# Hybrid decoder block on one core: low parts of all mixer panels by one engine, the experts written out, the router moved between output products

## The chip, the cores and the metric

The kernel runs on one core of a Trainium2 chip. The metric is the device time of one execution in microseconds (us); three runs of the kernel before gave 1209.8, 1211.57 and 1214.71 us, median 1211.57 us. Five engines work side by side, each with its own instruction stream: TensorE (PE: matrix products), VectorE (DVE), ScalarE (ACT), GpSimd (POOL) and SyncE (SP, which here only starts DMA transfers). They meet at semaphores: an instruction waits until a counter has reached a value.

## The reference

One decoder block over 16 meta tokens and 256 tokens of width 1024, in float32:

```python
h = concat([meta_tokens, x])                       # 272 tokens
proj = rms_norm(h, mix_norm_w) @ w_in              # 1024 -> z, xbc, dt, q, k, v, g_out, a_lr
# Mamba-2 heads: xbc = silu(causal conv of 4 taps); 16 heads, chunked scan
# GLA heads: decays log_sigmoid(a_lr @ w_decay_up + b_decay) / 16, 4 heads, chunks of 16
mixed = concat([rms_norm(y_ssd * silu(z)), rms_norm(o_gla) * silu(g_out)])
h = (h + mixed @ w_out)[16:]
t = rms_norm(h, ffn_norm_w)                        # 256 tokens
logits = t @ w_router + b_router                   # 32 experts, the best 4 of each token
for each token and chosen expert e:
    gate, up = split(t @ w_gate_up[e] + b_gate_up[e])
    gate, up = min(gate, 7), clip(up, -7, 7)
    y += softmax gate of e * (((up + 1) * gate * sigmoid(1.702 * gate)) @ w_down[e] + b_down[e])
out = rms_norm(h + y, final_norm_w)
```

The kernel reads the weights of all 32 experts.

## The kernel before, in words

**Mixer (about 15 to 203 us of the trace).** The columns of w_in are worked through as 44 panels of 128 columns, n = 8 to 51. To multiply in float32 precision with rounded operands, each panel and the tokens are split into a high part (`wh`, `uh`, rounded) and a low part (`wl`, `ul`, the rest), and PE sums three products for each 128 rows: wh uh, wh ul and wl uh (`split_mm`, L686 to L688), 24 products a panel. ACT makes wh in two halves (L1116). The low part's first half is DVE's (`low_half` of DVE, L1443), the second POOL's (L630); the four panels in `WHOLE` (38 to 41) have both halves made by DVE in one operation (`low_whole`, L1451). There are three buffers of wh and wl (`SPLITS`), so panel n+3 is split once panel n is multiplied. Around the panels, in the order in which the code is written, stand the convolution (`conv` on DVE, L1482, panels 8 to 19), the GLA decays (a scan on DVE, L1540; Exp on ACT, L1210 and L1211; `remaining_decay` on DVE), `xs_rows` (PE turns the convolved rows, L741; DVE scales them, L1567), the Mamba heads (`head_step`, panels 21 to 35) and the GLA scores (panels 36 to 39).

**Output projection (203 to 248 us).** 16 panels of w_out, k = 0 to 15, each times two tiles of 128 tokens and two halves of 512 columns. POOL still makes the second half of each low part here, and `ml`, the low part of the mixed tokens (L649).

**Router (248 to 262 us).** DVE weighs the rows (`weigh`, L1757), PE turns them (`turn_rows`, L893), DVE or ACT copies them to `xnT`, PE makes the logits (L900), three products that nobody reads (L937), then DVE picks the four experts, PE ranks the tokens (L941 to L945) and gathers the first expert's rows (L951).

**Experts (262 to 1201 us).** Each expert's weights come in six chunks of 2 MB: four of gate/up (i = 0 to 3, L977) and two of down (i = 4, 5, L1055). Ten slots hold chunks (`NSLOT`); chunk c of all 192 goes to slot c mod 10. The first ten loads are started during the mixer; each of the other 182 is started by SP when PE has used the chunk before it in its slot (`next_fill`, L571). PE, per expert: chunk 1 of gate/up, the sum of the expert before (`combine`, L969), chunks 2 and 3, the gathering of the next expert's rows (L960), both chunks of down (L1055), the bias (L986) and chunk 0 of the next expert. PE's code is a loop of six turns of five experts, and then two experts:

```python
with pe.Fori(0, TURNS) as r:
    for j in range(TURN):
        one_expert(r * TURN + j, 0, lambda i: chunk_ready(r, j, i), False)
for j in range(NE - TURN * TURNS):
    ...
```

DVE and ACT run a loop of one expert a turn, SP one of 30 loads a turn.

## Time and profile before

| | |
|---|---|
| runs, median of 3 | 1211.57 us |
| the profiled execution, its own time | 1212.84 us |
| its span, first to last instruction | 1211.1 us |
| mean granted clock of PE over the span | 0.982 |
| bytes moved by DMA | 440.89 MB |
| instructions | 17738 |
| PE busy | 95% |

The span is the profiler's; 1.7 us of the execution's own time lie outside it. A share of busy time is a mean over stages: the 40 slices of the page, each about 30 us, tell the mixer (the first seven) from the experts (from the tenth on). A matmul's end in the trace is modelled, so neighbours overlap a little; the starts are what to compare. A matrix product of float32 is shown as two records, so "x16" of L977 is 8 products.

### The profile page before, as it was taken

To read this page: it belongs to the slowest core of one execution; us is meant where nothing else is said; L and a number is where in the kernel's file an instruction comes from. 1 tells how busy PE (TensorE), PEld (TensorE's weight loads), DVE (VectorE), ACT (ScalarE), POOL (GpSimd) and SP (SyncE) were. 2 spreads that over 40 slices of the span, in tenths; PEclk is the share of its full clock that TensorE was granted. 3 is DMA by queue.
4 is the path that set the end of the run, shared out by engine and by line. 5 is a ranking of instruction groups with operands and counts; after the bars stand their busy time and mean duration, and the time that the engine had idled before them with its cause. 6 is when DMAs were issued, how large, how long until landed. Compare 5 with 4: busy or idle time off the path is not lost.

```text
span 1211.1 us, 17738 instructions
## 1 busy us (share of the span) xinstructions
PE 1145.2 (95%) x7198; PEld 536.9 (44%) x7198; DVE 347.3 (29%) x848; ACT 231.5 (19%) x475; POOL 93.8 (8%) x98
## 2 busy tenths in 40 slices
PE   6989999999999899998999989999799997999996
PEld 6989788863333233332333323333233332333332
DVE  6877866642112011210221102111111111111112
ACT  5755556630001000100100000000000000000002
POOL 3323025700000000000000000000000000000000
PEclk9999999989999899999999989999999998999999
DMA  9444259679999999999999999999999999999960
GB/s 314 164 139 140 71 206 354 263 290 404 428 429 427 424 410 429 427 429 425 428 425 428 427 412 416 429 428 426 426 418 429 427 428 413 417 429 426 429 294 36
DMA packets 46372, 440.89 MB, mean 364 GB/s; under 512 B 7050, under 2 KB 7124, under 8 KB 21716
## 3 DMA queue, kind: packets, MB, share of 16 engines
q1 hardware_dynamic: 45988, 438.74, 87.5%
q8 instruction: 70, 1.15, 0.4%
q0 software_dynamic: 304, 0.92, 0.2%
q14 instruction: 10, 0.08, 0.0%
HBM read 438.60 MB, written 1.05 MB: 363 GB/s over the span
## 4 chain that ended last, share of the span: by engine, by line
PE 84%; DVE 7%; issue 4%; ACT 4%; DMA 0%; POOL 0%; SPq 0%; ACTq 0%; DVEq 0%; POOLq 0%
PE bank L977 34%; PE bank L1055 19%; PE bank L969 5%; PE bank L686 4%; PE bank L688 4%; PE bank L687 4%; PE bank L986 3%; PE bank L993 3%; DVE u_tmp L1843 2%; PE bank L1045 2%; PE bank L960 2%; ACT u_tmp L1322 2%; DVE u_tmp L1848 1%; DVE u_tmp L1852 1%; DVE u_tmp L1845 1%
## 5 line engine op out<-in xcount | busy, mean ns | idle before, releaser
L977 PE MATMUL bank<-early,reg_s 128*64 128x512 f32 x832 | 203.5, 624 | 27.9 <-issue 27.3
L1843 DVE TENSOR_SCALAR u_tmp<-bank 128x512 f32<-128x512 f32 x32 | 22.1, 691 | 689.7 <-PE bank L977 689.7
L977 PE MATMUL bank<-ring,reg_s 128*64 128x512 f32 x800 | 177.2, 595 | 0.0
L977 PEld LDWEIGHTS bank<-early,reg_s 128*64 128x64 f32 x832 | 60.2, 141 | 166.1 <-issue 166.0
L1116 ACT ACTIVATE reg_s<-bank 128x128 f32<-128x128 f32 (+8 forms) x144 | 57.3, 421 | 347.9 <-PE bank L1055 245.9
L1322 ACT ACTIVATE u_tmp<-u_tmp 128x512 f32<-128x512 f32 x32 | 20.2, 630 | 530.4 <-DVE u_tmp L1843 530.4
L977 PEld LDWEIGHTS bank<-ring,reg_s 128*64 128x64 f32 x800 | 55.2, 137 | 119.6 <-issue 119.6
L686 PE MATMUL bank<-uh,wh 128*128 128x272 f32 (+1 forms) x352 | 105.0, 298 | 0.4 <-DVE reg_c L1482 0.4
L688 PE MATMUL bank<-uh,wl 128*128 128x272 f32 (+1 forms) x352 | 101.0, 287 | 0.0
L687 PE MATMUL bank<-ul,wh 128*128 128x272 f32 (+1 forms) x352 | 100.9, 287 | 0.0
L977 PE MATMUL bank<-last_slots,reg_s 128*64 128x512 f32 x416 | 92.1, 595 | 0.0
L1055 PE MATMUL bank<-ring,reg_s 128*64 128x512 f32 x416 | 92.1, 595 | 0.0
L1055 PE MATMUL bank<-early,reg_s 128*64 128x512 f32 x416 | 92.1, 595 | 0.0
L630 POOL TENSOR_TENSOR wl<-ring,wh 128x512 fp32r<-128x512 f32 x56 | 73.9, 1319 | 141.5 <-DVE wl L1443 124.3
L1116 ACT ACTIVATE wh<-ring 128x512 fp32r<-128x512 f32 x120 | 69.8, 622 | 17.5 <-PE bank L688 15.8
L686 PEld LDWEIGHTS bank<-uh,wh 128*128 128x128 f32 x352 | 67.5, 192 | 1.6 <-issue 0.8
L687 PEld LDWEIGHTS bank<-ul,wh 128*128 128x128 f32 x352 | 67.2, 191 | 0.0
L688 PEld LDWEIGHTS bank<-uh,wl 128*128 128x128 f32 x352 | 67.0, 190 | 0.0
L969 PE MATMUL bank<-reg_s 64*128 64x512 f32 x264 | 65.7, 616 | 0.7 <-ACT reg_s L1116 0.7
L1443 DVE TENSOR_TENSOR wl<-ring,wh 128x512 fp32r<-128x512 f32 x56 | 50.1, 894 | 32.8 <-ACT wh L1116 32.6
L1055 PEld LDWEIGHTS bank<-ring,reg_s 128*64 128x64 f32 x416 | 28.7, 137 | 62.5 <-issue 62.5
L1055 PEld LDWEIGHTS bank<-early,reg_s 128*64 128x64 f32 x416 | 28.7, 137 | 62.5 <-issue 62.5
(278 smaller groups left out, 1204.2 us busy)
## 6 DMA issues: line engine op xcount, KB each, us to landing
early<-in_w_gate_up_dram SPq DMA_DIRECT2D x52, 2048.0 KB, 14.2
ring<-in_w_gate_up_dram SPq DMA_DIRECT2D x50, 2048.0 KB, 14.5
ring<-in_w_down_dram SPq DMA_DIRECT2D x26, 2048.0 KB, 14.0
last_slots<-in_w_gate_up_dram SPq DMA_DIRECT2D x26, 2048.0 KB, 15.2
early<-in_w_down_dram SPq DMA_DIRECT2D x26, 2048.0 KB, 14.3
last_slots<-in_w_down_dram SPq DMA_DIRECT2D x12, 2048.0 KB, 16.0
ring<-in_w_in_dram SPq DMA_DIRECT2D x11, 2048.0 KB, 8.0
ring<-in_w_out_dram SPq DMA_DIRECT2D x4, 2048.0 KB, 8.5
```

Of the source, the lines that this page charges most:

```text
L630: g.tensor_tensor(halves(wl, b)[1], panel_halves(n)[1], halves(wh, b)[1].bitcast(F32), ALU.subtract).then_inc(wl_g, 1)
L686: mm(o, w0, u0, start=first, stop=False, skip_group_check=unchecked)
L687: mm(o, w0, u1, start=False, stop=False, skip_group_check=unchecked)
L688: return mm(o, w1, u0, start=False, stop=final, skip_group_check=unchecked)
L969: last = mm(bk[4 + 2 * t + half][:, :], gT[r:r + SLOTS, t * P:(t + 1) * P], yS[r:r + SLOTS, :], start=False, stop=False, skip_group_check= ...
L977: last = mm(bk[up][half * SLOTS:(half + 1) * SLOTS, :], xg[:, k, :], w[:, k % 2, up * D + half * 512:up * D + (half + 1) * 512], start=Fal ...
L986: mm(bk[up][half * SLOTS:(half + 1) * SLOTS, :], esel[NE * up:NE * (up + 1), :], bgu[NE * up:NE * (up + 1), half * 512:(half + 1) * 512], ...
L1055: last = mm(bk[2][half * SLOTS:(half + 1) * SLOTS, :], actT[:, j, i - 4, :], w[:, j, half * 512:(half + 1) * 512], start=False, stop=(i == ...
L1116: return a.activation(out, in_, ACT.Copy)
L1322: a.activation(sigS, gateS, ACT.Sigmoid, scale=ALPHA).then_inc(sig_a, 1)
L1443: v.tensor_tensor(halves(wl, b)[0], panel_halves(n)[0], halves(wh, b)[0].bitcast(F32), ALU.subtract).then_inc(wl_v, 1)
L1843: v.tensor_scalar(by_hidden_tile(gateS), hidden_rows(bk[0][:, :]), LIMIT, None, ALU.min).then_inc(clip_v, 1)
```

## The change

- `WHOLE` goes from the four panels 38 to 41 to all 44 mixer panels, 8 to 51: DVE makes each low part in one operation of 128x1024, POOL none of them. The panels of w_out stay as they were.
- PE's experts are written out: 32 copies of `one_expert` with constants in place of the loop. DVE, ACT and SP keep their loops.
- The last three panels of w_out are ordered by token tile, and the turning of rows and the logits of the first tile stand between the last products of the second. The filler products at the router's end are four of 256 columns, where three of 416 were.
- The first chunk's two halves are released one by one (`first_half_t`, then `used`), and SP loads the slot's next chunk as two halves; the gathering of the first expert's other rows stands between the two.
- The GLA scan on DVE goes behind the copies of `cb`, ACT's Exp behind the high halves of panel 22, `xs_rows` ahead of the query products, `remaining_decay` from panel 21 to 22.
- PE runs 16 filler products before its first input and 6 before the first split product.

```diff
-WHOLE = range(38, 42)
+WHOLE = range(8, 52)
...
+            e, i = NSLOT // CHUNKS, NSLOT % CHUNKS
+            for half, freed_by in enumerate((first_half_t, used)):
+                sp.wait_ge(freed_by, 1)
+                rows = slice(2 * half, 2 * half + 2)
+                sp.dma_start(slots[0].rearrange("p (k n) -> p k n", k=4)[:, rows, :],
+                             chunk_source(e, i).rearrange("p (k n) -> p k n", k=4)[:, rows, :]).then_inc(landed[0], 16)
             with sp.Fori(0, TURNS) as r:
-                for q in range(CHUNKS * TURN):
+                for q in range(1, CHUNKS * TURN + 1):
                     next_fill(r, q)
-            for q in range(CHUNKS * NE - NSLOT - CHUNKS * TURN * TURNS):
+            for q in range(1, CHUNKS * NE - NSLOT - CHUNKS * TURN * TURNS):
                 next_fill(TURNS, q)
...
+            def keep_busy(times):
+                for _ in range(times):
+                    mm(bk[7][:, 0:P], ident[:, :], ident[:, :], start=True, stop=True)
+            keep_busy(16)
...
+            keep_busy(6)
             pe.wait_ge(low_v, 5)
...
+            def out_rows(k, t, half):
                 n = NPJ + k
                 b = n % SPLITS
                 pe.wait_ge(ml_g, k + 1)
-                order = [(half, t) for half in range(2) for t in range(2)] if k < 15 else [(half, t) for t in range(2) for half in range(2)]
-                for i, (half, t) in enumerate(order):
-                    if k == 15 and i == 3:
-                        turn_rows(0)
-                    pe.wait_ge(*((wl_v, n - FIRST + 1), (wl_g, upper_halves(n)))[half])
-                    cols, toks = slice(half * 512, (half + 1) * 512), slice(t * P, (t + 1) * P)
-                    last = split_mm(bk[4 + 2 * t + half][:, :], (mh[:, k % 8, toks], ml[:, k % 8, toks]),
-                                    (wh[:, b, cols], wl[:, b, cols]), False, False, True)
-                    if k < 15 and i == 1:
-                        last.then_inc(half_t, 1)
-                    if k == 15 and i < 3:
+                pe.wait_ge(*((wl_v, n - FIRST + 1), (wl_g, upper_halves(n)))[half])
+                cols, toks = slice(half * 512, (half + 1) * 512), slice(t * P, (t + 1) * P)
+                return split_mm(bk[4 + 2 * t + half][:, :], (mh[:, k % 8, toks], ml[:, k % 8, toks]),
+                                (wh[:, b, cols], wl[:, b, cols]), False, False, True)
+            for k in range(13):
+                for half in range(2):
+                    for t in range(2):
+                        last = out_rows(k, t, half)
+                    last.then_inc((half_t, wo_t)[half], 1)
+            for k in range(13, 16):
+                for half in range(2):
+                    last = out_rows(k, 0, half)
+                    if k == 15:
                         last.then_inc(tile_t, 1)
-                    if i == 3:
-                        last.then_inc(wo_t, 1)
+            for k in range(13, 16):
+                last = out_rows(k, 1, 0)
+            last.then_inc(tile_t, 1)
+            turn_rows(0)
+            out_rows(13, 1, 1).then_inc(wo_t, 1)
             turn_rows(1)
-            turn_rows(2)
+            out_rows(14, 1, 1).then_inc(wo_t, 1)
             pe.wait_ge(router_in, 32)
             logits(0, 0)
+            out_rows(15, 1, 1).then_inc(wo_t, 1)
+            logits(0, 1)
+            turn_rows(2)
             turn_rows(3)
-            logits(0, 1)
             logits(1, 0)
             logits(1, 1).then_inc(lg_t, 1)
-            for i in range(3):
-                mm(bk[1][:, 0:PACK], ident[:, :], minmask[:, :], start=True, stop=True)
+            for i in range(4):
+                mm(bk[1][:, 0:SEQ], ident[:, :], minmask[:, 0:SEQ], start=True, stop=True)
...
-                gate_up_chunk(chunk, 0)
-                first_gather(range(4, KC)).then_inc(gath_t, 1)
+                w = chunk.rearrange("p (k n) -> p k n", k=2)
+                for k in range(2):
+                    for up in range(2):
+                        last = gate_up(k, w, up)
+                    last.then_inc((first_half_t, used)[k], 1)
+                    if k == 0:
+                        first_gather(range(4, KC)).then_inc(gath_t, 1)
             def last_sum(p):
...
             first_experts(0, chunk_ready(0, 0, 0))
-            with pe.Fori(0, TURNS) as r:
-                for j in range(TURN):
-                    one_expert(r * TURN + j, 0, lambda i: chunk_ready(r, j, i), False)
-            for j in range(NE - TURN * TURNS):
-                e = TURN * TURNS + j
-                one_expert(e, 0, lambda i: chunk_ready(TURNS, j, i), e == NE - 1)
+            for e in range(NE):
+                one_expert(e, 0, lambda i: chunk_ready(e // TURN, e % TURN, i), e == NE - 1)
...
-            act.wait_ge(dec_v, 7)
-            a.activation(gb, ga, ACT.Exp, scale=1.0 / TAU).then_inc(dec_a, 1)
-            a.activation(gc, ga, ACT.Exp, scale=-1.0 / TAU).then_inc(dec_a, 1)
             for n in range(QQ, NPJ):
                 if n not in GLA_STEPS:
                     high_halves(n + 2)
+                if n == QQ:
+                    act.wait_ge(dec_v, 7)
+                    a.activation(gb, ga, ACT.Exp, scale=1.0 / TAU).then_inc(dec_a, 1)
+                    a.activation(gc, ga, ACT.Exp, scale=-1.0 / TAU).then_inc(dec_a, 1)
...
             def low_half(n):
+                if n in WHOLE:
+                    return low_whole(n)
...
-            dve.wait_ge(dec_v, 6)
-            v.tensor_tensor_scan(ga, resets, gc, 0.0, ALU.mult, ALU.add).then_inc(dec_v, 1)
             next_low(18)
             conv(19)
             for g in range(2):
                 dve.wait_ge(cb_t, g + 1)
                 v.tensor_copy(cb[:, g, :], bk[4 + g][:, 0:PACK]).then_inc(cb_v, 1)
+            dve.wait_ge(dec_v, 6)
+            v.tensor_tensor_scan(ga, resets, gc, 0.0, ALU.mult, ALU.add).then_inc(dec_v, 1)
...
+                if n in (20, 21):
+                    for g in range(3 * (n - 20), 3 * (n - 19)):
+                        xs_rows(g)
                 if QQ <= n < KK:
                     h = n - QQ
                     dve.wait_ge(pj_full, full(n))
...
             weigh(0)
             weigh(1)
+            weigh(2)
             turned(0)
-            weigh(2)
+            mean_of(0)
+            rstd_of(0)
             weigh(3)
-            mean_of(0)
             turned(2)
-            rstd_of(0)
             turned(3)
             mean_of(1)
             rstd_of(1)
```

On PE, between the fifth and the sixth expert, the rows before are these (L1055 chunks 4 and 5 of the fifth expert, L986 the bias, L977 gate/up, L969 the sum; the branch is the loop's):

```order
L1055 MATMUL bank<-last_slots,reg_s 64x512 x16
L1060 REGISTER_ALU
L986 MATMUL bank<-reg_m,reg_s 64x512 x4
L1000 REGISTER_ALU
L977 MATMUL bank<-early,reg_s 64x512 x8
L1093 REGISTER_ALU
L1093 COMPARE_AND_BRANCH
```

And now, at the same place (L1083, L1011, L1002 and L994 are the same lines under their new numbers):

```order
L1083 MATMUL bank<-last_slots,reg_s 64x512 x16
L1011 MATMUL bank<-reg_m,reg_s 64x512 x4
L1002 MATMUL bank<-early,reg_s 64x512 x16
L994 MATMUL bank<-reg_s 128x512 x4
L1002 MATMUL bank<-early,reg_s 64x512 x16
L1061 MATMUL bank<-ident,reg_s 128x128 x2
```

The branch and the register work are gone; chunk 0 of the sixth expert runs on into its chunk 1.

On PE, at the end of the output projection, the rows before are these (L686 to L688 a product of w_out, L893 `turn_rows`, L900 the logits, L937 the filler):

```order
L893 MATMUL bank<-ident,reg_m 128x128 x4
L686 MATMUL bank<-wh,uh 128x512
L687 MATMUL bank<-wl,uh 128x512
L688 MATMUL bank<-wh,ul 128x512
L893 MATMUL bank<-ident,reg_m 128x128 x8
L900 MATMUL bank<-u_tmp,xnT 128x32 x4
L893 MATMUL bank<-ident,reg_m 128x128 x4
L900 MATMUL bank<-u_tmp,xnT 128x32 x12
L937 MATMUL bank<-tables,ident 128x416 x3
```

And now (L704 to L706 the product, L912 `turn_rows`, L919 the logits, L962 the filler):

```order
L912 MATMUL bank<-ident,reg_m 128x128 x4
L704 MATMUL bank<-wh,uh 128x512
L705 MATMUL bank<-wl,uh 128x512
L706 MATMUL bank<-wh,ul 128x512
L919 MATMUL bank<-u_tmp,xnT 128x32 x4
L704 MATMUL bank<-wh,uh 128x512
L705 MATMUL bank<-wl,uh 128x512
L706 MATMUL bank<-wh,ul 128x512
L919 MATMUL bank<-u_tmp,xnT 128x32 x4
L912 MATMUL bank<-ident,reg_m 128x128 x8
L919 MATMUL bank<-u_tmp,xnT 128x32 x8
L962 MATMUL bank<-tables,ident 128x256 x4
```

Behind the last product stood three turnings and all four parts of the logits; now it is two turnings and three parts, and the filler has 1024 columns for 1248.

On DVE, at panels 18 to 20 of the mixer, the rows before are these (L1482 the convolution, L1540 the scan, L1443 a half low part, L1545 the copies of `cb`, L1567 `xs_rows`, L1666 a query product):

```order
L1540 SCALAR_TENSOR_TENSOR reg_a<-reg_s,reg_a 128x1088
L1443 TENSOR_TENSOR wl<-ring,wh 128x512
L1482 SCALAR_TENSOR_TENSOR reg_c<-bank,par,reg_c 128x271
L1482 SCALAR_TENSOR_TENSOR reg_c<-bank,par,reg_c 128x270
L1482 SCALAR_TENSOR_TENSOR reg_c<-bank,par,reg_c 128x269
L1545 COPY reg_s<-bank 128x416 x2
L1443 TENSOR_TENSOR wl<-ring,wh 128x512
L1666 SCALAR_TENSOR_TENSOR reg_q<-bank,reg_m 128x256
L1567 TENSOR_TENSOR reg_x<-bank,tables 128x512 x3
```

And now (L1484, L1515, L1576, L1578, L1600 and L1702 in their place):

```order
L1484 TENSOR_TENSOR wl<-ring,wh 128x1024
L1515 SCALAR_TENSOR_TENSOR reg_c<-bank,par,reg_c 128x271
L1515 SCALAR_TENSOR_TENSOR reg_c<-bank,par,reg_c 128x270
L1515 SCALAR_TENSOR_TENSOR reg_c<-bank,par,reg_c 128x269
L1576 COPY reg_s<-bank 128x416 x2
L1578 SCALAR_TENSOR_TENSOR reg_a<-reg_s,reg_a 128x1088
L1484 TENSOR_TENSOR wl<-ring,wh 128x1024
L1600 TENSOR_TENSOR reg_x<-bank,tables 128x512 x3
L1702 SCALAR_TENSOR_TENSOR reg_q<-bank,reg_m 128x256
```

The scan moved behind the copies of `cb`, the scaling of the rows ahead of the query product, and every low part is twice as wide.

## Rows read from the trace of the kernel before

**Rows 1.** The page: the DMA share and rate in 40 slices.
```profile
DMA  9444259679999999999999999999999999999960
GB/s 314 164 139 140 71 206 354 263 290 404 428 429 427 424 410 429 427 429 425 428 425 428 427 412 416 429 428 426 426 418 429 427 428 413 417 429 426 429 294 36
```

**Rows 2.** The chain that ended last (start us, us, what): experts and the end.
```profile
284.69 7.02 PE bank L1055 x32
...
368.22 7.02 PE bank L1055 x32
...
396.07 7.02 PE bank L1055 x32
...
407.69 2.94 issue
...
414.29 1.97 issue
...
433.66 7.02 PE bank L1055 x32
...
1183.40 5.33 PE bank L977 x24
...
1193.66 7.04 PE bank L1055 x32
```

**Rows 3.** PE's waits (line, for whom: us in total, times, longest).
```profile
PE bank L977 <- issue: 27.3, 10, 3.6
PE bank L1045 <- DVE u_tmp L1852: 13.3, 32, 1.1
...
PE bank L741 <- DVE reg_s L1545: 1.8, 1, 1.8
PE bank L751 <- DVE reg_r L1562: 1.7, 1, 1.7
...
PE bank L977 <- ACT reg_s L1116: 0.7, 1, 0.7
```

**Rows 4.** Five stretches: us, busy of each engine, PE's clock, DMA share, GB/s.
```profile
45.00:50.00 5.00, 5.00 (x43) 4.82 (x42) 4.89 (x9) 3.57 (x5) 2.10 (x2) 1.00 0.30 69
85.00:90.00 5.00, 5.00 (x46) 4.58 (x44) 4.33 (x12) 2.32 (x5) 2.48 (x2) 1.00 1.00 381
470.00:555.00 85.00, 83.82 (x520) 30.11 (x518) 14.03 (x39) 6.81 (x15) 0.00 (x0) 1.00 1.01 427
410.00:415.00 5.00, 3.67 (x6) 0.76 (x6) 0.00 (x0) 0.00 (x0) 0.00 (x0) 0.50 1.04 436
1172.00:1174.00 2.00, 2.00 (x16) 0.49 (x12) 0.00 (x0) 0.50 (x1) 0.00 (x0) 1.00 0.17 66
```

**Rows 5.** SP's refills: the third and fourth, and issue to landing of all.
```profile
277.59 3.75 SPq L571 DMA_DIRECT2D early<-in_w_gate_up_dram  x2
...
DMA to landing us min/median/max: 8.0/14.9/20.5
```

**Rows 6.** The low parts: DVE's halves and whole panels (ns min/median/max).
```profile
L1443 DVE TENSOR_TENSOR wl<-ring,wh x56: 654/693/1631, 16.1 to 238.7; 128x512 fp32r<-128x512 f32 x56
L1451 DVE TENSOR_TENSOR wl<-ring,wh x4: 1218/1218/1219, 134.7 to 154.7; 128x1024 fp32r<-128x1024 f32 x4
```

**Rows 7.** Timeline of PE at its start.
```profile
14.78 0.59 PE L686 MATMUL bank<-uh,wsm_parts 128*128 128x272 f32 x1 [1.73 <-DVE ul L1416]
20.39 0.38 PE L699 MATMUL bank<-ident,reg_v 128*128 128x128 f32 x1
```

**Rows 8.** Timeline of the router: POOL's last `ml`, PE's filler and rank, DVE's choice.
```profile
242.36 0.74 POOL L649 TENSOR_TENSOR ul<-reg_m,uh 128x256 fp32r<-128x256 f32 x1
...
253.66 4.51 PE L937 MATMUL bank<-tables,ident 128*128 128x416 f32 x6
257.96 0.23 PE L941 MATMUL bank<-sq,u_tmp 128*128 128x32 bf16 x1
...
255.78 0.59 DVE L1791 TENSOR_REDUCE sq<-reg_m 128x64 bf16<-128x256 f32 x1
```

More of the change, by code:

```diff
@@ L153, in hybrid_moe_kernel @@
         uh = over("uh", [P, KC, T], F32R, u_at)
-        xnT = over("xnT", [P, KC, SEQ], F32, u_at)
+        xnT = over("xnT", [P, 2, KC, P], F32, u_at)
         tmp = u_tmp[:, KC * T:].rearrange("p (a n) -> p a n", a=2)
@@ L360, in hybrid_moe_kernel @@
         first_t = sem("first_t")
+        first_half_t = sem("first_half_t")
         xg_rest = sem("xg_rest")
@@ L455, in in_first_sweep, with landed_count @@
             return c % NSLOT, c // NSLOT + 1
+        def landed_count(slot, fill):
+            return 16 * fill + (16 if slot == 0 and fill >= 2 else 0)
         def first_sweep_fills(slot):
@@ L899, in logits @@
                 for k in range(4 * part, 4 * part + 4):
-                    last = mm(bk[0][:, t * NE:(t + 1) * NE], xnT[:, k, t * P:(t + 1) * P], wr[:, k, :],
+                    last = mm(bk[0][:, t * NE:(t + 1) * NE], xnT[:, t, k, :], wr[:, k, :],
                               start=(k == 0), stop=(k == KC - 1))
                 return last
-            for k in range(16):
+            def out_rows(k, t, half):
                 n = NPJ + k
@@ L997, in chunk_ready @@
             def chunk_ready(r, j, i):
-                slot, fill = in_first_sweep(CHUNKS * j + i)
-                pe.wait_ge(landed[slot], r * (16 * CHUNKS * TURN // NSLOT) + 16 * fill)
+                c = CHUNKS * j + i
+                if isinstance(r, int):
+                    c += r * CHUNKS * TURN
+                slot, fill = in_first_sweep(c)
+                pe.wait_ge(landed[slot], landed_count(slot, fill))
                 return slots[slot]
             def chunk_again(p, e, i):
-                pe.wait_ge(landed[i], e * 16 + (p * NE * 16 + 16 * (first_sweep_fills(i) - NE + 1)))
+                pe.wait_ge(landed[i], e * 16 + (p * NE * 16 + landed_count(i, first_sweep_fills(i)) + 16 * (1 - NE)))
                 return slots[i]
@@ L1221, in _ @@
                     copy(by_query[:, j % 2, 0:(j + 1) * CH], bk[2 + j % 2][:, 0:(j + 1) * CH]).then_inc(byq_a, 1)
-                if n == 22:
+                if n == 23:
                     act.wait_ge(dec_v, 9)
@@ L1280, in turned @@
                 act.wait_ge(xt_t, 2)
-                copy(xnT[:, 4:8, 0:P], bk[1][:, :].rearrange("p (k n) -> p k n", k=4)).then_inc(xt_a, 1)
+                copy(xnT[:, 0, 4:8, :], bk[1][:, :].rearrange("p (k n) -> p k n", k=4)).then_inc(xt_a, 1)
             def take_root(t):
@@ L1448, in low_whole @@
                 dve.wait_ge(wh_a, 2 * m + 2)
-                dve.wait_ge(pj_full, full(n - SPLITS))
+                if m >= SPLITS:
+                    dve.wait_ge(pj_full, full(n - SPLITS))
                 slot = ring[:, (m // 4) % MRING, :].rearrange("p (k c) -> p k c", k=KC)
@@ L1673, in _ @@
                     v.tensor_tensor(ga[:, h * T:(h + 1) * T], bk[n % 2][:, 0:T], ga[:, h * T:(h + 1) * T], ALU.mult).then_inc(pj_v, 1)
-                if n in (20, 21):
-                    for g in range(3 * (n - 20), 3 * (n - 19)):
-                        xs_rows(g)
-                if n == 21:
+                if n == 22:
                     remaining_decay()
@@ L1738, in turned @@
                 dve.wait_ge(xt_t, i + 1)
-                v.tensor_copy(xnT[:, 4 * half:4 * half + 4, t * P:(t + 1) * P],
+                v.tensor_copy(xnT[:, t, 4 * half:4 * half + 4, :],
                               bk[i][:, :].rearrange("p (k n) -> p k n", k=4)).then_inc(xt_v, 1)
```

## The prediction

> **What bounds the kernel now.** I read the slices of the page first. From the eleventh slice on the DMA engines are full, at 410 to 429 GB/s in each slice until the transfers end [rows 1]. PE is as good as full there too, so the page leaves open which of the two sets the pace. The chain of waits tells: it runs through PE from 284.69 us to 1200.70 us, and the starts of L1055, once an expert, give the period. Inside the loop that is 396.07 - 368.22 = 27.85 us; at one place the next start comes 433.66 - 396.07 = 37.59 us later, with two idle times of 2.94 and 1.97 us in it that are put down to no releaser ("issue") [rows 2]. PE has ten such idle times in the whole trace, 27.3 us together, and no wait for a chunk [rows 3]. Ten is two for each of the five branches back of a loop of six turns. All together: from 284.69 to 1193.66 lie 31 periods, 908.97 us; 31 x 27.85 = 863.35; so the five seams cost 45.6 us, 9.1 each. The idle part of the one shown is 4.91 of 9.74 us; the rest is PE at half speed behind it (granted clock 0.50 from 410 to 415 us [rows 4]: 1.2 of 2.4 GHz).
>
> Then the stream. A chunk is 2.097 MB. In a long stretch without a seam the DMA gives 427 GB/s at a share of 1.01 [rows 4], so 4.91 us a chunk and 29.5 us an expert. Between seams PE takes an expert in 27.85 us, 1.6 us less than the stream needs to replace it. PE lives off its ten slots, and the seams let the stream catch up: issue to landing swings between 8.0 and 20.5 us [rows 5], where one chunk alone takes 4.91. The reader is to see both limits at once: without seams PE would outrun a stream that is already full.
>
> How much of the lead is left at the end? The last landing is at about 1172.5 us (share 0.17 from 1172 to 1174, 66 GB/s [rows 4], which is 0.13 MB). PE ends L1055 at 1193.66 + 7.04 = 1200.70 [rows 2], 28.2 us later. Those are chunks that lie in SBUF and wait for PE.
>
> **The change, part by part.**
>
> *Experts written out.* Five seams go, 45.6 us of PE. The stream allows less.
> First, the lead at the end is used up. A PE that is always held by the stream starts chunk 3 of the last expert as it lands. Chunk 2's 16 records and half of chunk 3's are the 5.33 us from 1183.40, so chunk 3 began at about 1183.40 + 5.33 x 2/3 = 1186.95, and from there to the end of chunk 5 it took 13.75 us [rows 2]. Chunk 5 lands two intervals, 9.82 us, after chunk 3, so PE ends 13.75 - 9.82 = 3.9 us after the last landing (from chunk 5 alone it is 3.5). 28.2 becomes 3.9: **-24.3 us**.
> Second, the stream itself lost time behind the seams. SP issued the third refill at 277.59 [rows 5]; from there to 1172.5 are 894.9 us for 180 chunks, and 180 x 4.91 = 884. Of the 10.9 us, a transfer's latency and some instruction fetches remain; behind a seam, when PE frees slots late, the queue runs short (slices of 410 to 418 in [rows 1]). I take **-8 us**, bounds 0 and -10.9.
> DVE, ACT and SP keep their loops. I cost that at nothing: SP's loads have at least 8 us of queue ahead of them [rows 5].
>
> For the rate itself there is a ceiling. The Trainium skill (DMA: Bandwidth & Descriptors, Bandwidth) puts the fabric at 435.2 GB/s; a chunk would take 4.82 us by it and the 180 chunks 867 us, 17 less than I count, so the sum by it would be 1160 us. The trace has no long stretch above 429, so I stay at 427.
>
> *Router and first expert.* The filler L937 held PE until the rank began at 257.96 us, though the choice was made at 255.78 + 0.59 = 256.37 [rows 8]. With 1024 columns for 1248 it takes 3.7 us instead of 4.5 at the same clock, so 0.8 us go at least, 1.6 at most. Ahead of it, one turning and one part of the logits moved to before the last product, where they still cost PE their time; they only take DVE's and ACT's answers off the path. Against it: tile 0 now wants panel 15 some 2.8 us after panel 13 starts, not 5.6, and POOL's last `ml` ends at 242.36 + 0.74 = 243.1 [rows 8], about 0.6 us too late. I take -1.3, bounds 0 and -2.5. In the first expert the gathering of the other rows lies between the halves of chunk 0, so PE's 0.7 us wait for ACT's copy [rows 3] goes, and the load of its first half is issued before its second half is used. Chunk 0's second half is released later than now, which gives some back. I take -1.2, bounds 0 and -2. Both bring the stream's start forward: **-2.5 us**.
>
> *Mixer.* The 24 products ahead of the first panel take 20.39 - 14.78 = 5.61 us [rows 7]; in the mixer PE starts 43 records in 5 us [rows 4], 2.8 us for 24. Fillers on an otherwise idle PE should bring that pace: up to -2.8. The price is on DVE: a whole low part takes 1.218 us where a half takes 0.693 [rows 6], 0.53 more on 40 panels, 21 us of DVE. It is hidden where DVE has room. At 85 to 90 us it is busy 4.33 of 5; 46 records are 1.5 panels (24 and about 7 of the heads each), which add 0.8, so it is full there, and its lead of a panel has to cover the rest. At 45 to 50 it is busy 4.89 of 5 [rows 4], so 0.53 a panel doesn't fit. About six panels are like that: +3 us, which eats the start's gain. Behind every low part wait the convolution and the freeing of PE's bank on DVE's queue, and ACT's taps behind those. The moved scan takes 2.4 us of DVE out of the way of the `cb` copies, for which PE waited 1.8 us (L741); the wait of 1.7 us at L751 comes after the scan as well as before [rows 3], so I count only 1 us of the 3.5. Sum **-1 us**, bounds -5 (all gains) and +8 (15 panels of 0.53 on the path). POOL gets idle; nobody waits for it in the mixer.
>
> Sum on the profiled execution's own time, 1212.84 us (span 1211.1 and 1.7 around it; 1.3 above the runs' median of 1211.57): 1212.84 - 24.3 - 8 - 2.5 - 1 = **1177 us**. A difference under 0.5%, 6 us, is what a measurement of this kernel can't tell from none.
>
> **The rivals.**
>
> *PE stays the bound.* If the stream gives more than 427 when its queue is long, all 45.6 us come: 1212.84 - 45.6 - 3.5 = 1164. For: single stretches of 436 [rows 4]. Against: 429 in no slice exceeded, with three transfers or more queued.
>
> *The stream gets slower.* With nine loads queued instead of three, or all PE code fetched beside them, it might hold only 417 GB/s, as in the lowest slices [rows 1]: 5.03 us a chunk, 180 x 0.12 = 21 us more: 1198. Against: those slices lie behind seams, and issue to landing of 20.5 us already is a queue of four.
>
> *PE's clock falls at each wait for a chunk.* In about the last eight experts PE waits some 1.6 us each. A fall costs 9.74 - 4.91 = 4.8 us [rows 2]; once PE is that far behind, it has no wait for three experts, and the stream runs on into free slots, so it costs the end one fall: 1182. The 32 waits of PE for DVE of up to 1.1 us [rows 3] left the clock at 1.00 over 470 to 555 us [rows 4], which speaks against it. The Trainium skill (TensorE: Matmul & The Clock Gate, HAM oscillation) tells of a kernel whose every tile ended in a DMA wait that lowered the clock anew; for this kernel that rule gives the 1182 above.
>
> *Slower: the written-out code starves PE.* The same instructions must still come, now without a pause, over full DMA engines. If PE idled for them half a seam's idle time, 2.46 us, in each expert: 31 x 2.46 = 76, so 1177 is out of reach and PE alone gives 1212.84 - 49.1 + 76 = 1240. It turns slower than before from 49.1 / 31 = 1.6 us an expert. Against: the body of five experts is straight code already, and all ten idle times lie at its seams [rows 3].
>
> *The seams aren't the branch's.* If PE waits there for something that comes every 30 chunks, they stay, and only 3.5 us go: 1209.
>
> **How the numbers follow.** The forecast has 0.67 (its own range 1170 to 1187, from the bounds of the stream and the mixer), PE as the bound 0.08, a slower stream 0.12, the clock 0.06, starving 0.04, seams that stay 0.03. 1165 to 1194 leaves out the last two, about half of the slower stream and most of the PE bound. Faster by over 0.5% (under 1205.5): 0.92; within: 0.04; slower: 0.04.
>
> **What would show it.** Right: no idle "issue" at L977 in the experts; L1055 starts 27.85 us apart for some 20 experts and then about 29.5; waits of PE on the chunks' loads only in the last ten; issue to landing rising past 30 us; the last landing near 1162 and the end of L1055 about 4 us behind it. The mixer: the wait at L741 gone, that at L751 (under its new line) still there, DVE over 90% busy from 30 to 60 us. The router: the rank starts with the choice and not with the filler's end. Wrong: idle times spread over the experts, a DMA rate away from 427 with a share of 1.0, or a first L1055 more than 5 us from 281 us.

## The result, and the profile after

The changed kernel takes 1194.96 us (median of 4 runs, 1194.7 to 1197.29) against 1211.61 us of the kernel before (4 runs): a ratio of 0.9864, 95% interval 0.984 to 0.9888. The forecast was 1177, so 18 us of the gain are missing. The profiled execution's span went from 1211.1 to 1193.0 us.

The page after, its slices and queues (q8 is the queue that fetches instructions: packets, MB, share of 16 engines):

```profile
DMA  9443228879999999999999999999999999999993
GB/s 311 175 141 125 88 107 351 307 256 352 428 428 428 426 428 427 427 427 427 428 428 427 427 427 426 428 428 427 427 428 426 429 428 426 427 428 426 428 427 166
q8 instruction: 59, 0.97, 0.3%
```

The low slices of [rows 1] (410 to 418) are gone. PE's waits after (line, for whom: us in total, times, longest):

```profile
PE bank L1002 <- DMA early<-in_w_gate_up_dram: 7.5, 11, 1.1
PE bank L1002 <- DMA ring<-in_w_gate_up_dram: 5.8, 10, 1.1
PE bank L782 <- DVE sq L1621: 3.8, 2, 3.6
PE bank L704 <- DVE reg_q L1702: 2.9, 2, 2.1
PE bank L1002 <- DMA last_slots<-in_w_gate_up_dram: 2.7, 5, 0.6
...
PE bank L770 <- DVE reg_r L1595: 1.4, 1, 1.4
```

The ten waits of [rows 3] without a releaser are gone too, and 26 waits for chunks of weights (16.0 us) have come. The chain of waits in the experts (start us, us, what) shows the change-over, from PE's period (792.84 - 764.99 = 27.85) to the stream's ((879.45 - 820.72) / 2 = 29.37):

```profile
764.99 7.02 PE bank L1083 x32
...
792.84 7.02 PE bank L1083 x32
...
820.72 7.04 PE bank L1083 x32
...
827.91 43.99 DMA last_slots<-in_w_gate_up_dram
...
879.45 7.04 PE bank L1083 x32
```

So the experts did what was forecast. What didn't fit lies at both ends. The first L1083 starts at 291.64, not near 281: the first w_out product starts at 212.11 for 203.17, so the mixer is **8.94 us longer**, and router and first expert give back 2.0. And the stream doesn't end sharply (us, busy of each engine, PE's clock, DMA share, GB/s):

```profile
1168.00:1170.00 2.00, 1.45 (x8) 0.48 (x8) 0.00 (x0) 0.00 (x0) 0.00 (x0) 1.00 0.63 270
1170.00:1172.00 2.00, 2.00 (x12) 0.57 (x8) 0.69 (x1) 0.58 (x1) 0.00 (x0) 1.00 0.50 213
1172.00:1174.00 2.00, 0.91 (x6) 0.37 (x4) 1.92 (x5) 0.43 (x2) 0.00 (x0) 1.00 0.52 221
1174.00:1176.00 2.00, 2.00 (x10) 0.62 (x11) 0.87 (x3) 0.00 (x0) 0.00 (x0) 1.00 0.44 188
```

For some 9 us at the end only about half of the 16 DMA engines still have work. A chunk lands in 16 parts; in the trace's landing records eight of the last chunk's parts are there by 1170.5, and the other eight come between 1176.3 and 1178.4. SP's last two loads, after and before (start of the first and the last, then us from issue to landing):

```profile
L576 SPq DMA_DIRECT2D early<-in_w_down_dram x2: 333/772/1212, 1127.7 to 1131.8; - x2
DMA to landing us min/median/max: 45.8/46.2/46.6
```

```profile
L571 SPq DMA_DIRECT2D early<-in_w_down_dram x2: 339/340/342, 1150.2 to 1153.7; - x2
DMA to landing us min/median/max: 18.9/19.6/20.3
```

So the last chunk lands at 1131.8 + 46.6 = 1178.4, and before at 1153.7 + 20.3 = 1174.0. The end of L1083, 1175.60 + 7.04 = 1182.64, lies 4.2 us behind that (the lag, from here on); before it was 1200.70 - 1174.0 = 26.7. The spans add up: +8.94 (mixer) - 2.0 (router, first expert) - 2.5 (third refill to last landing, 896.4 to 893.9) - 22.5 (lag) = -18.1.

### The profile page after: what moved, and what is told of

Read it like the earlier page. It is cut to its first block, busy times and chain, and to the rows that moved or that the text cites. A ratio compares the mean times of both kernels' runs of the same rounds, so it can differ in the third digit from the quotient of the medians.

```text
span 1193.0 us, 17677 instructions
## 1 busy us (share of the span) xinstructions
PE 1135.5 (95%) x7244; PEld 537.9 (45%) x7244; DVE 361.8 (30%) x848; ACT 231.0 (19%) x475; POOL 41.6 (3%) x58
## 4 chain that ended last, share of the span: by engine, by line
PE 55%; DMA 23%; DVE 10%; ACT 5%; issue 4%; POOL 2%; SPq 0%; DVEq 0%; POOLq 0%; ACTq 0%
PE bank L1002 22%; PE bank L1083 15%; DMA early<-in_w_gate_up_dram 8%; DMA last_slots<-in_w_gate_up_dram 8%; DMA ring<-in_w_gate_up_dram 7%; PE bank L994 3%; PE bank L1018 2%; PE bank L704 2%; POOL wl L642 2%; PE bank L1011 2%; PE bank L706 2%; PE bank L705 2%; DVE u_tmp L1876 2%; ACT wh L1145 2%; PE bank L1073 2%
## 5 line engine op out<-in xcount | busy, mean ns | idle before, releaser
L1002 PE MATMUL bank<-early,reg_s 128*64 128x512 f32 x832 | 186.7, 596 | 7.5 <-DMA early<-in_w_gate_up_dram 7.5
L1002 PE MATMUL bank<-ring,reg_s 128*64 128x512 f32 x800 | 179.2, 596 | 5.8 <-DMA ring<-in_w_gate_up_dram 5.8
L1002 PEld LDWEIGHTS bank<-early,reg_s 128*64 128x64 f32 x832 | 57.5, 137 | 132.7 <-issue 120.2
L1002 PEld LDWEIGHTS bank<-ring,reg_s 128*64 128x64 f32 x800 | 55.6, 137 | 127.1 <-issue 117.7
L704 PE MATMUL bank<-uh,wh 128*128 128x272 f32 (+1 forms) x352 | 105.9, 301 | 5.6 <-DVE reg_q L1702 2.9
L706 PE MATMUL bank<-uh,wl 128*128 128x272 f32 (+1 forms) x352 | 101.3, 288 | 0.0
L1002 PE MATMUL bank<-last_slots,reg_s 128*64 128x512 f32 x416 | 93.2, 596 | 2.7 <-DMA last_slots<-in_w_gate_up_dram 2.7
L1083 PE MATMUL bank<-ring,reg_s 128*64 128x512 f32 x416 | 92.1, 595 | 0.0
L1083 PE MATMUL bank<-early,reg_s 128*64 128x512 f32 x416 | 92.1, 595 | 0.0
L704 PEld LDWEIGHTS bank<-uh,wh 128*128 128x128 f32 x352 | 67.6, 192 | 8.6 <-DVE reg_q L1702 3.4
L706 PEld LDWEIGHTS bank<-uh,wl 128*128 128x128 f32 x352 | 67.3, 191 | 0.0
L994 PE MATMUL bank<-reg_s 64*128 64x512 f32 x264 | 65.6, 615 | 0.7 <-ACT reg_s L1145 0.7
L1484 DVE TENSOR_TENSOR wl<-ring,wh 128x1024 fp32r<-128x1024 f32 x44 | 53.6, 1221 | 28.5 <-ACT wh L1145 28.4
L1002 PEld LDWEIGHTS bank<-last_slots,reg_s 128*64 128x64 f32 x416 | 28.7, 137 | 66.0 <-issue 59.4
L1083 PEld LDWEIGHTS bank<-ring,reg_s 128*64 128x64 f32 x416 | 28.7, 137 | 62.5 <-issue 62.5
L1083 PEld LDWEIGHTS bank<-early,reg_s 128*64 128x64 f32 x416 | 28.7, 137 | 62.5 <-issue 62.2
## 6 DMA issues: line engine op xcount, KB each, us to landing
early<-in_w_gate_up_dram SPq DMA_DIRECT2D x52, 2048.0 KB, 33.1
last_slots<-in_w_down_dram SPq DMA_DIRECT2D x12, 2048.0 KB, 37.4
```

Source lines behind the costliest of these rows:

```text
L704: mm(o, w0, u0, start=first, stop=False, skip_group_check=unchecked)
L706: return mm(o, w1, u0, start=False, stop=final, skip_group_check=unchecked)
L994: last = mm(bk[4 + 2 * t + half][:, :], gT[r:r + SLOTS, t * P:(t + 1) * P], yS[r:r + SLOTS, :], start=False, stop=False, skip_group_check= ...
L1002: last = mm(bk[up][half * SLOTS:(half + 1) * SLOTS, :], xg[:, k, :], w[:, k % 2, up * D + half * 512:up * D + (half + 1) * 512], start=Fal ...
L1083: last = mm(bk[2][half * SLOTS:(half + 1) * SLOTS, :], actT[:, j, i - 4, :], w[:, j, half * 512:(half + 1) * 512], start=False, stop=(i == ...
L1484: v.tensor_tensor(wl[:, b, :].rearrange("p (k c) -> p k c", k=KC), slot[:, :, (m % 4) * P:(m % 4 + 1) * P], wh[:, b, :].rearrange("p (k c) ...
```

## The experiments

**1. The low parts in halves by DVE and POOL again.**

```diff
-WHOLE = range(8, 52)
+WHOLE = range(38, 42)
```

> The changed kernel with POOL again making the second half of each low part in panels 8 to 37 and 42 to 51. Theory (the whole low part on DVE is what costs the mixer its time; the other edits of the mixer gain): panel 51 then starts about 6 us before its time in the kernel before, 15 us earlier than in the changed kernel, and the time is 1178 to 1182 us. Rival (the moved decays cost the time at panels 24 to 26, the low parts little): panel 51 stays later than before and the time is 1188 to 1194 us.

Measured: 1181.37 us, ratio 0.9731 [0.971, 0.9751], span 1179.7; panel 51 starts 4.34 us earlier than before, 13.3 earlier than in the changed kernel. All of the mixer's loss is the whole low parts; the change's other parts gain 4.34 us there.

**2. The decays back in their old places** (DVE's scan ahead of the `cb` copies, ACT's two Exp ahead of panel 22, `xs_rows` and `remaining_decay` as before).

> The changed kernel with the scan, ACT's Exp, the scaling of the rows and the remaining decay back where they were before. Theory (low parts cost, moved decays gain): the 4 us gained at panels 20 to 23 go and nothing comes back behind them, 1197 to 1200 us. Rival (the moved decays hold up panels 24 to 26): those 5 us come back, 1189 to 1192 us.

Measured: 1199.36 us, ratio 0.9875 [0.9855, 0.9894]; panel 51 starts 13.90 us later than before. The moved decays gain 5 us beside the whole low parts.

**3. Where the whole low part is expensive.** In panels 21 to 35 DVE makes it behind the heads' work instead of ahead of it:

```diff
-                if n not in GLA_STEPS:
+                if n not in GLA_STEPS and n not in HEAD_STEPS:
                     low_half(n + 2)
...
+                if n in HEAD_STEPS:
+                    low_half(n + 2)
```

> The changed kernel with one thing altered: in panels 21 to 35 DVE makes the low part of panel n+2 behind the Mamba step and not ahead of it; DVE's work stays the same. Theory (a round trip: ACT's second half, DVE's whole low part, DVE's seg, ACT's Exp, and again, longer than PE's panel): the chain is cut, most of the 13 us lost from panel 23 to panel 37 come back, 1182 to 1186 us, and DVE's busy time stays at 362 us. Rival (DVE has not enough time for the wider operations): nothing changes, 1193 to 1196 us.

Measured: 1187.92 us, ratio 0.9791 [0.9762, 0.982], above the 1182 to 1186 expected. The runs spread from 1183.49 to 1191.36: the two shorter have a mean granted clock of 0.998 and 0.996, the two longer 0.991 and 0.990; what lowered it I didn't find. The profiled one is that of 1183.49, and its panel 51 starts 1.77 us earlier than before. The same 44 whole parts, so as many microseconds of DVE, now cost 10.7 us less there, and 7.0 us by the medians: most of the price is in the order, not in the load.

**4. The low parts whole from panel 22 on only.**

```diff
-WHOLE = range(8, 52)
+WHOLE = range(22, 52)
```

> The changed kernel with the low parts of panels 8 to 21 made in halves by DVE and POOL as before, those of panels 22 to 51 whole by DVE. Round-trip theory (price in the heads' panels 24 to 37 from the ACT-DVE-ACT circle, about 13 us; conv panels about 2.7 us): panel 51 starts 2 to 3 us earlier than in the changed kernel, about 206 us, and the time is 1195 - 2.7 = about 1192 us. Rival, that the whole form costs because DVE's load has no slack left from the conv panels on and the delay of 13 us is built up there: panel 51 starts about 10 us earlier, and the time is about 1185 us.

Measured: 1194.79 us, ratio 0.9822 [0.9783, 0.9861]; panel 51 starts only 0.65 us earlier than in the changed kernel, less than the theory's 2 to 3, and far from the rival's 10. It is also less than the same mixer varies by: panel 51 starts at 208.60 in the changed kernel, at 210.19 in experiment 5 and at 209.72 in experiment 6. In panels 14 to 18 the shift against before does grow by 2.4 us, but later waits swallow most of it. So the heads' panels are where it costs.

**5. The stream alone?** One line more, so that 31 of 32 sums aren't made:

```diff
-                combine()
+                if not isinstance(p, int):
+                    combine()
```

> The changed kernel with the PE products that add an expert's rows to the output left out for 31 of the 32 experts, so that the output holds the last expert's share alone; the weights are streamed as they were. Theory, that in the experts' second half the stream sets the time: PE has some 2 us less per expert, the wait for chunks sets in within the first few experts, the lag of PE at the end shrinks from 6.2 us to about 3 to 4 us, and the span is 1193 - 2 to 3 = about 1190 us (the stream's own 427 GB/s from 285 us on does not change). Rival, that PE is still the bound: the span falls by the products left out, 31 x about 2 us, to about 1130 us.

Measured: 1194.38 us (one run), span 1192.7; PE is busy 1081 us where it was 1135.5, and waits 69 us for chunks. The stream sets the end, and 54 us of PE's work less change nothing there, not even the lag: 1175.22 + 7.04 - 1178.0 = 4.3 us for 4.2. The theory had wanted 2 to 3 us off it.

**6. PE's loop of five experts back in the changed kernel.**

```diff
-            for e in range(NE):
-                one_expert(e, 0, lambda i: chunk_ready(e // TURN, e % TURN, i), e == NE - 1)
+            with pe.Fori(0, TURNS) as r:
+                for j in range(TURN):
+                    one_expert(r * TURN + j, 0, lambda i: chunk_ready(r, j, i), False)
+            ...
```

> The changed kernel with PE's loop of five experts put back. Theory (the five seams stop PE; the written-out code made the stream the bound): ten idle times at the seams, PE's first down product at about 264 us as now, 45.6 us of seams, 1217 to 1221 us. Rival (the time of the experts is the stream's either way, and the seams never counted): 1194 to 1198 us.

Measured: 1197.58 us, ratio 0.9872 [0.9846, 0.9898]. Here my theory fell: the same branch costs 4.3 us a time on the mean, not 9.1. The chain through the first one (start us, us, what):

```profile
404.11 7.02 PE bank L1086 x32
411.13 1.02 PE bank L1011 x8
412.14 3.58 PE bank L1002 x16
415.73 2.80 issue
418.53 5.35 PE bank L1002 x16
...
436.68 3.58 PE bank L1086 x15
```

One idle time of 2.80, where [rows 2] had two. From 404.11 to 436.68 are 32.57 us, 4.7 more than a period. Something else of the change makes a branch cheaper. The instruction queue showed 70 packets before, 71 here, 59 written out. A new theory: it hangs on where the loop's code lies in PE's program, and the 22 filler products ahead of the mixer had moved it.

**7. The kernel before with the 22 fillers, and the loop put back without them.**

```diff
+            keep_busy(16)
...
+            keep_busy(6)
```

> The kernel before with one addition: the 22 filler products of the changed kernel's start (16 ahead of the input's turns, 6 ahead of the small weights). The loop of experts stays. Theory A, that the size of a seam hangs on where the loop's first instructions lie in PE's program (the fillers, with the other edits, pushed them along): the seams change from 9.1 us with two issue waits each to some other size; if they become those of the run with the loop put back (one wait, about 4.4 us each), 1212.8 - 2.2 (start) - 5 x 4.7 = about 1187 us. Theory B, that it hangs on how the stream and PE stand to each other at the seam: seams stay at 9.1 us with two waits (10 issue waits or so), and the kernel gives about 1210.5 us.

> The changed kernel with PE's loop of five experts put back, as in the earlier run (1197.6 us, seams of 4.3 us with one issue wait each), and now without the 22 filler products at the start. Theory A, place of the loop's first instructions in PE's program: the seams change; if they go back to 9.1 us with two waits each, 1197.6 + 2.2 (start) + 5 x 4.7 = about 1223 us, and the waits L1002 <- issue number ten or so. Theory B, how the stream and PE stand to each other: seams stay at 4.3 us with one wait, and the kernel gives about 1200 us.

Measured: the kernel before with the fillers 1186.52 us, ratio 0.976 [0.9722, 0.9799], seams of 3.1 to 5.0 us with one idle time each. The loop put back without fillers 1190.11 us, ratio 0.9789 [0.9751, 0.9827]: **no seam at all**, 27.85 us from one L1084 to the next through the first four branches, the stream's 29.37 at the fifth, and 26 instruction packets for 70. The first is the number of theory A. In the second the seams changed as A wanted, but the other way: they didn't grow, they vanished. Theory B falls in both. There is a place where the loop costs nothing.

**8. The kernel before, moved.** Products of 8 columns as padding, while PE waits for its input. By a count of the built program (two instructions a product, a weight load and a multiply, and four where it is float32, as its two records show) the loop moves by about 52; in the traces 5527 PE instructions stand ahead of the first branch for 5476:

```diff
             pe.wait_ge(consts, 4)
+            for _ in range(13):
+                mm(bk[7][:, 0:8], ident[:, :], ident[:, 0:8], start=True, stop=True)
             for i in range(5):
```

> The kernel before with 13 products of 8 columns put ahead of the input's turns, where PE waits for its input anyway; nothing else is changed. They push the loop of experts along in PE's program by some 52 instructions, to about the place (up to whole blocks of 256) that it had in the run without fillers, where the loop had no issue wait at all. Theory A, that the place alone decides whether the loop's code is fetched again at each turn: no issue wait at L977's place, experts 27.84 us apart through the branches, the instruction queue at about 26 packets instead of 70, the stream as the bound from about the 22nd expert on, and about 1180 us (1187.0 of the run without fillers, less 8 us for the earlier first expert). Theory B, that the place doesn't decide and the fillers at the start help by something else: the seams of 9 us stay, with 70 packets, and the kernel gives 1210 to 1213 us.

Measured: **1177.83 us**, ratio 0.9697 [0.9673, 0.9721], span 1176.3. Nothing of the change is in it. Its page, the waits of PE, the chain through the first branch, and a stretch of the router:

```profile
q8 instruction: 26, 0.43, 0.1%
```

```profile
PE bank L979 <- DMA ring<-in_w_gate_up_dram: 3.8, 7, 0.5
PE bank L979 <- DMA early<-in_w_gate_up_dram: 3.8, 7, 0.6
PE bank L979 <- DMA last_slots<-in_w_gate_up_dram: 2.2, 4, 0.5
```

```profile
393.51 7.02 PE bank L1057 x32
...
421.36 7.02 PE bank L1057 x32
```

```profile
254.00:258.00 4.00, 3.61 (x24) 1.66 (x22) 3.42 (x18) 1.85 (x4) 0.00 (x0) 1.00 1.00 426
```

From the fifth to the sixth expert now 27.85 us, where [rows 2] had 37.59. The mixer stands as before (panel 51 +0.12 us). The first expert comes 2.6 us earlier because the router's filler and what follows it ran in the trace of before at half the clock, and here at the full one (the filler 4.51 us in [rows 8], 2.34 here):

```profile
254.00:258.00 4.00, 4.00 (x7) 1.68 (x7) 2.28 (x12) 1.50 (x3) 0.00 (x0) 0.50 0.99 422
```

That row is of the kernel before. What lowered the clock in it I didn't follow up, so 2.6 us of this run's gain aren't shown to come from the loop's place.

**9. All together: the loop at that place, with the halves by POOL; then with the fillers, and padding by a whole block.**

> The changed kernel with PE's loop put back, without the fillers (loop at the place with no issue waits), and with the low parts made in halves by DVE and POOL as before. Theory (the loop's place, the round trip of the whole low parts, and a stream that instruction fetches hold back, each apart and adding up): no issue wait, 26 instruction packets, panel 51 about 11 us earlier than in the run without fillers, a tail of the stream of about 3 us, and 1190.1 - 13 = about 1177 us. Rival, that written-out code feeds PE better than the loop at its best place: not under the 1181.4 us of the written-out kernel with the halves back.

> The same with the 22 fillers back and 42 products of 8 columns ahead of them, so that the loop lies 255 instructions further along than in the kernel without fillers, that is, at the same place within a block of 256 but for one instruction. Theory: no issue wait, 26 packets or one more, the start's 2.2 us won, and about 1175 us, the fastest of all. Rival, that the place counts from something other than blocks of 256: seams of 4 to 9 us with issue waits are back, 70 packets, and 1181 us or more.

> The kernel with the loop and the halves back (1177.0 us), with four filler products of 512 columns at the start (three ahead of the input's turns, one ahead of the small weights) in place of none: the start gets the changed kernel's 2.2 us back, and the loop lies only some 15 instructions further along than at its place without issue waits. Theory, that a shift of so little leaves the loop resident: no issue wait, 26 instruction packets, and 1175 us. Other outcome, that the good place is narrower than that: issue waits at the loop's branches and 70 packets again, some 22 us of PE's time in five seams and a longer tail of the stream, 1180 us or more.

Measured: the first 1177.01 us, ratio 0.9692 [0.9668, 0.9715], no seam, 26 packets: 4.4 us under the written-out kernel with halves (1181.37), though its first down product comes 3.0 us later (281.33 to 278.29). The second, 255 instructions further on: 1191.03 us, ratio 0.9804 [0.9781, 0.9828]. Its time missed, since the padding of 84 records took 18 us ahead of the first input, but its loop has no idle time and 27 packets, as the theory of blocks wanted. The third, 15 instructions further on than the first: 1178.22 us, ratio 0.9722 [0.97, 0.9743]; two of five seams are back:

```profile
PE bank L1002 <- issue: 7.7, 2, 4.4
```

and 44 packets. So the good place is narrow, and this is its edge. The first and the kernel of point 8 are the fastest that I have, and can't be told apart.

## Why the prediction was wrong, step by step

The steps of the span from before to after, by the runs (spans): 1211.1 to 1176.3 by moving the loop (-34.8, with the 2.6 of the router's clock in it); to 1175.2 by the change's other parts without fillers and whole low parts (-1.1); to 1179.7 by writing the experts out and the fillers (+4.5); to 1193.0 by the whole low parts (+13.3). Against the forecast, term by term, 9.9 us were missed in the mixer, 5.5 in the stream, 1.8 in the lag and 0.5 in router and first expert, 17.7 together; the mixer and the stream are where it failed.

**The mixer: "-1 us, bounds -5 and +8", measured +8.94.** The failed step is "it is hidden where DVE has room": I set 0.53 us a panel against DVE's busy time. What costs is a round trip between two engines that each work in order. In the changed kernel (ACT, then DVE; start us, us, engine, line):

```profile
85.88 0.55 ACT L1262 ACTIVATE reg_s<-reg_s 128x416 f32<-128x416 f32 x1 [1.28 <-DVE reg_s L1614]
86.33 1.13 ACT L1145 ACTIVATE wh<-ring 128x512 fp32r<-128x512 f32 x2
90.26 0.55 ACT L1262 ACTIVATE reg_s<-reg_s 128x416 f32<-128x416 f32 x1 [2.80 <-DVE reg_s L1614]
```

```profile
87.50 1.23 DVE L1484 TENSOR_TENSOR wl<-ring,wh 128x1024 fp32r<-128x1024 f32 x1 [1.16 <-ACT wh L1145]
88.64 0.43 DVE L1708 TENSOR_TENSOR reg_a<-bank,reg_a 128x272 f32<-128x272 f32 x1
88.99 0.43 DVE L1709 TENSOR_TENSOR reg_a<-bank,reg_a 128x272 f32<-128x272 f32 x1
89.34 0.89 DVE L1614 SCALAR_TENSOR_TENSOR reg_s<-bank,tables 128x256 f32<-128x256 f32 x3
```

ACT's Exp of a head (L1262) is followed by both halves of wh; only then can DVE's whole low part run, which sits in DVE's queue ahead of the decay products (L1614) that the next Exp needs. Once round is 90.26 - 85.88 = 4.38 us. The kernel before, at the same place:

```profile
85.94 0.55 ACT L1232 ACTIVATE reg_s<-reg_s 128x416 f32<-128x416 f32 x1 [1.38 <-DVE reg_s L1581]
...
89.28 0.55 ACT L1232 ACTIVATE reg_s<-reg_s 128x416 f32<-128x416 f32 x1 [1.74 <-DVE reg_s L1581]
```

```profile
87.04 0.69 DVE L1443 TENSOR_TENSOR wl<-ring,wh 128x512 fp32r<-128x512 f32 x1 [0.41 <-ACT wh L1116]
```

3.34 us: a half low part waits for a half of wh. The difference of 1.04 us is one more half on ACT and one more on DVE. Four steps in a row, 85.88 to 103.44, are like that; behind 107 us before has steps of 4.24 and 3.14 in turn, on the mean the 3.70 of after. From the first to the last of the sixteen Exps it is 56.3 us after (76.4 to 132.7) and 46.3 before (80.0 to 126.3). PE meets part of that at the heads' end, where it waits 3.6 us at L782, as shown above; at the same place before (L763) it waited 0.7. With 1.16 us idle ahead of each low part, DVE wasn't even full. Putting the low part behind the decay products (experiment 3) took it off the circle. The conv panels, where I had put the +3, cost 0.65 in the end, which is within what the mixer varies by. The start came 2.2 us earlier of the 2.8 forecast; without the fillers it still came 1.0 (7) and 0.4 (9) earlier, so not all of it is theirs. The decays gave more than the 1 us that I counted (5.0).

**The stream: "-8 us, bounds 0 and -10.9", measured -2.5.** I reckoned that without seams the stream would run from third refill to last landing without a loss. Without a seam *and* without the extra fetches it nearly does: 886.2 us in the moved kernel before, 10.2 less than the 896.4. But the written-out code has to be fetched over the same DMA engines, 59 packets for 26:

| kernel | instruction packets | third refill to last landing, us |
|---|---|---|
| before, moved (8) | 26 | 886.2 |
| loop, halves (9) | 26 | 886.3 |
| loop without fillers (7) | 26 | 886.4 |
| wide fillers (9) | 44 | 890.5 |
| written out, halves (1) | 59 | 893.8 |
| after | 59 | 893.9 |
| loop put back (6) | 71 | 895.3 |
| before with fillers (7) | 71 | 895.3 |

The kernel before (70 packets, 896.4 us) has no such gap, its parts land from 1170.8 to 1174.0; that its longer seams let the late half catch up is a guess. I had mentioned "all PE code fetched beside them" only under a rival that lowers the rate; the rate in the slices never fell (426 to 429).

**The lag: "-24.3 us", measured -22.5.** Used up as forecast: it ends at 4.2 us, for 3.9. What was mis-sized is the start of it: I read the last landing before off the DMA share, at 1172.5, and it is at 1174.0, so there were 26.7 us to lose and not 28.2. The stream's tail has no part in it. In the moved kernel before, with its short tail, the lag is 1158.43 + 7.04 - 1161.3 = 4.2 too.

**Router and first expert: "-2.5", measured -2.0.** Near in size by luck: the clock gave it, and not the edits. I priced the filler "at the same clock", and it went from 4.51 us at half clock to 1.97 (8 records, L962) at the full one. The moved kernel before has the old router at the full clock: from the first w_out product (203.30) to the first down product are 78.8 us there, and 79.5 in the changed kernel (81.5 before). By stages: to the rank 52.8 us there and 54.2 in the changed kernel (and in the first kernel of point 9), so the new order costs 1.4; from the rank to the first down product 26.1 and 25.3, so the split first chunk gives 0.7. The rank now waits 0.8 us for DVE's choice, as forecast.

**The seams.** That 45.6 us of PE go by writing the loop out was right. That they belong to the branch as such was not, and the rival that doubted it was put at 0.03 with the wrong reason (something that comes every 30 chunks). Idle times that no releaser explains were a question to ask of the instruction queue's row, 70 packets, which I passed over. The Trainium skill (Runtime: NRT & Kernel Launch, Instruction fetch mechanics) says that code is fetched in blocks of 16 KiB, 256 instructions, that PE's instruction memory holds 128 KiB, and that a taken branch to code outside the current window of two such pages must wait for a fetch. The runs agree on the blocks (1.16 MB in 71 packets are 16.4 KB each) and on the wait: each of the five branches back brings (71 - 26) / 5 = 9 packets, or none. They don't agree on two pages: a turn of the loop is 1740 PE instructions in the trace, about seven blocks (14783 of the written-out kernel came in 59 packets), and 26 packets show it held whole; the measurement decides. The Trainium skill says at the same place that kernels therefore prefer full unrolling where they can. Here the loop, where it was held, beat the unrolled code by 4.4 us, and it fetched 26 packets for 59 beside a full stream.

Right were: 27.85 us an expert up to about the nineteenth, then 29.37; no idle issue; no fall of the clock at a chunk wait; the end of L1083 about 4 us behind the last landing; issue to landing (medians of 33.1 to 37.4 us); L741's wait gone and L751's still there (1.4 at L770); DVE 94% busy from 30 to 60 us. The wrong sign that I had named, a first L1055 more than 5 us from 281, is the one that came.

## What to carry to other kernels

When an engine's branch shows idle time without a releaser, look at the instruction queue's packets first: if their number grows with the turns, a shift of the loop by a few dozen instructions can be worth more than unrolling, and any edit ahead of it can win or lose that by accident, so compare two kernels only with this row beside their times. An operation that is merged or made longer must be priced on every chain that goes out and back through its queue, not by the engine's busy share. Where a stream of DMA is the bound, code that is fetched beside it counts as traffic, and more than by its bytes.

## What of the hardware I had not expected

- 13 products that nobody reads, at a place where PE is idle, took 37 us (3%) off a kernel of 1215 us. The shift of the loop against the kernel before, by the program's count (the traces' PE instructions ahead of the first branch agree to within 1), and what its branch then cost: 0 instructions 9.1 us; 51 and 52 none; 67 6.0 and 4.9 at two of five branches; 87 3.1 to 5.0; 139 3.5 to 4.7; 307 none.
- How wide the good place is between 0 and 52, and what decides at 67 which branches fetch again, wasn't tried.
- A fetched block of 16 KiB costs a full stream about 0.2 us (an estimate from the eight rows of the table), five times its share of bytes.
- PE products of 8 columns in float32 came 18.09 us for 84 records, 0.215 each: no cheaper than the 32 records with 128 columns right behind them (6.67 us, 0.208 each). Twelve more with 128 columns took 1.50 us ten microseconds later, 0.125 each.
